# One more turn of the matrix products ahead of two of the attention's transposes and of two of RWKV's steps

### Which function is being tuned?

```python
# first block, RWKV: r, k, v and the codes are columns of one input projection
w_log = -softplus(-(w0 + tanh(wd) @ w_up)) - 0.5
decay = exp(-exp(w_log))
a  = sigmoid(a0 + wa @ a_up)
g  = sigmoid(wg) @ g_up
kk = (k * k_k).reshape(B, S, H, N)
kk = kk / maximum(sqrt(sum(kk * kk)), 1e-12)
k  = k * (1.0 + (a - 1.0) * k_a)
...                                    # the recurrence over the tokens
# second block, attention: 8 heads, each of two maps of 256 queries by 512 keys
q = axial_rope(rmsnorm(split_qk(p[..., Q_OFF:K_OFF]), q_norm_w[l]), row, col)
k = axial_rope(rmsnorm(split_qk(p[..., K_OFF:V_OFF]), k_norm_w[l]), row, col)
k_all = concatenate([k, k_c], axis=2)
s = einsum('bhqd,bhkd->bhqk', qi, k_all) * scale
p = softmax(s).reshape(B, ATTN_HEADS, 2, Q_BLOCK, Lk)
o = einsum('bhqk,bhkd->bqhd', p[:, :, 0] - lam * p[:, :, 1], v_all)
```

### What does the change do?

A turn is added ahead of the attention's transposes of the roped rows (`da_turn`) and of the probabilities (`da_probs_turn`), ahead of RWKV's first matmuls (`rw_up`: three more turns in the first token tile, one more in the second) and ahead of its transposes (`rw_turn`). No instruction is added or taken away.

```diff
                 v, shifted = base(sv, 3)
                 step("rw_shift", q=q, u=u, loaded=loaded, v=v)
-                yield
+                for _ in range(4 if t == 0 else 2):
+                    yield
                 (bank,), free, (turn,) = take(1)
                 up = tick(st)
                 sig = tick(sa)
...
                 v, made = base(sv, 5)
                 step("rw_mix", q=q, u=u, v=v, ex=ex)
+                yield
                 yield
                 yield
                 yield
...
                 v, roped = base(s.prep_v, 3)
                 step("da_rope", v=v)
                 yield
+                yield
                 bank, free, turn = spare.take()
                 bank2, free2, turn2 = spare.take()
                 turned = tick(s.prep_t)
...
                 v, d = base(dv, 3)
                 step("da_mix", t=t, e=e, v=v, lam_in=lam_in)
+                yield
                 yield
                 while a_t_free[0] is None:
                     yield
```

### Where does the old version spend its time?

How to read it: one execution, slowest core, us unless ns; L and a number is a source line. 1 busy time by engine, 2 the same in 40 slices (tenths; PEclk the granted TensorE clock), 3 DMA queues, 4 the chain that set the end, 5 groups by cost and what they waited for, 6 DMA issues and landing times. The chain is left out here.

```text
span 3147.3 us, 32819 instructions
## 1 busy us (share of the span) xinstructions
PE 2845.3 (90%) x12732; PEld 2285.8 (73%) x12732; DVE 2225.7 (71%) x2950; ACT 1344.4 (43%) x1674; POOL 132.8 (4%) x196
## 2 busy tenths in 40 slices
PE   2679989886999998999889998989998999999999
PEld 2568768765787777777667876767876888888887
DVE  6868587666777987888677667776766765555656
ACT  2333243233544444444555445554445444444443
POOL 0020111010000000000000001110000000000000
PEclk9889989888999999999999999999999999999999
DMA  8886476576666765766657985556875765555554
GB/s 346 334 309 228 153 250 210 174 285 242 231 248 236 256 245 217 252 245 235 228 184 263 319 297 195 200 191 241 297 260 199 255 226 187 181 182 186 187 187 147
DMA packets 140251, 732.21 MB, mean 233 GB/s; under 512 B 17408, under 2 KB 19264, under 8 KB 78784
## 3 DMA queue, kind: packets, MB, share of 16 engines
q1 hardware_dynamic: 72384, 504.92, 44.1%
q10 hardware_dynamic: 57280, 189.36, 17.5%
q0 software_dynamic: 10432, 35.83, 3.4%
HBM read 708.57 MB, written 21.47 MB: 232 GB/s over the span
## 5 line engine op out<-in xcount | busy, mean ns | idle before, releaser
L2501 DVE TENSOR_TENSOR w_lo<-raw,w_hi 128x1024 fp32r<-128x1024 f32 (+1 forms) x880 | 1067.6, 1222 | 570.3 <-ACT w_hi L2237 566.5
L2237 ACT ACTIVATE w_hi<-raw 128x1024 fp32r<-128x1024 f32 (+1 forms) x880 | 921.4, 1056 | 908.8 <-PE psum L1913 872.7
L1911 PE MATMUL psum<-w_hi,act_a_hi 128*128 128x512 f32 (+1 forms) x2016 | 834.3, 414 | 87.0 <-DVE w_lo L2501 55.3
L1912 PE MATMUL psum<-w_lo,act_a_hi 128*128 128x512 f32 (+1 forms) x2016 | 812.0, 403 | 0.0
L1913 PE MATMUL psum<-w_hi,act_a_lo 128*128 128x512 f32 (+1 forms) x2016 | 811.8, 403 | 0.0
L1911 PEld LDWEIGHTS psum<-w_hi,act_a_hi 128*128 128x128 f32 x2016 | 391.2, 194 | 192.7 <-DVE w_lo L2501 67.8
L1913 PEld LDWEIGHTS psum<-w_hi,act_a_lo 128*128 128x128 f32 x2016 | 390.3, 194 | 92.0
L1912 PEld LDWEIGHTS psum<-w_lo,act_a_hi 128*128 128x128 f32 x2016 | 391.5, 194 | 83.5
L1911 PE MATMUL psum<-w_hi,act_b_hi 128*128 128x512 f32 x640 | 264.3, 413 | 5.5 <-DVE w_lo L2501 5.5
L1912 PE MATMUL psum<-w_lo,act_b_hi 128*128 128x512 f32 x640 | 257.4, 402 | 0.0
L1913 PE MATMUL psum<-w_hi,act_b_lo 128*128 128x512 f32 x640 | 256.6, 401 | 0.0
(11 more groups left out here) (443 smaller groups left out, 2729.8 us busy)
## 6 DMA issues: line engine op xcount, KB each, us to landing
raw<-w_ff SPq DMA_DIRECT2D x128, 1024.0 KB, 4.8
mod_raw<-w_mod ACTq DMA_DIRECT2D x192, 512.0 KB, 5.4
raw<-w_ffn_up SPq DMA_DIRECT2D x88, 1024.0 KB, 6.3
raw<-w_in SPq DMA_DIRECT2D x80, 1024.0 KB, 6.7
mod_raw<-w_ada ACTq DMA_DIRECT2D x128, 512.0 KB, 4.8
raw<-w_ffn_down SPq DMA_DIRECT2D x44, 1024.0 KB, 5.7
raw<-w_in_moba SPq DMA_DIRECT2D x24, 1024.0 KB, 5.9
x_res<-w_ada SPq DMA_DIRECT2D x16, 1024.0 KB, 7.4
```

The source lines that it names most:

```text
L1911: e.matmul(out, act.hi[:, k0 + k, rows], hi[:, k, :], start=first and k == 0, stop=False)
L1912: e.matmul(out, act.hi[:, k0 + k, rows], lo[:, k, :], start=False, stop=False)
L2237: e.activation(hi, src, ACT.Copy).then_inc(s.w_hi, 1)
L2501: return e.tensor_tensor(out, a, b, op)
```

### How fast was the old version?

| | |
|---|---|
| median of 3 runs | 3146.07 us (3142.31 to 3147.82) |
| the profiled execution's own time | 3149.18 us |
| span of the profiled execution | 3147.3 us |
| PE busy (matmul) | 2845.3 us, 90% |
| DVE busy | 2225.7 us, 71% |
| ACT busy | 1344.4 us, 43% |
| mean granted TensorE clock | 0.96 of full speed |

### What happened to the run time?

| | before | after |
|---|---|---|
| median of 4 runs | 3146.95 us (3142.31 to 3149.5) | 3105.18 us (3104.61 to 3113.07) |
| the profiled execution's own time, its span | 3149.18, 3147.3 us | 3104.91, 3103.0 us |
| PE busy | 2845.3 us | 2831.0 us |
| DVE, ACT busy | 2225.7, 1344.4 us | 2225.1, 1344.2 us |

A forecast was written before the change was run, and what follows sets the result against it. PE bound by its own order, standing at matmuls with unready operands. Attention 27 plus RWKV 15 gave 42 us, taken as 36 for waits turning into w_lo waits: 3146 - 36 = 3110 us, range 3090 to 3132.

The forecast's parts named there:

- 6 were taken off: Whole kernel: freed waits often turn into waits for w_lo, so the summed gain of 42 us was taken as 36.
- The bound: Attention, 285 us: PE idle 45 us, held by its order at matmuls with unready operands; no other engine full.
- The attention's term: Transposes of roped rows (19.3 us of waits) and probabilities (16.6): three quarters of 35.9 us gained, 27 us.
- The longest waits: Attention's transposes: waits up to 3.9 us outlast an added turn of 2.7 us or more, so not all is gained.
- RWKV's term: RWKV's transposes (12.2 us of waits) and first matmuls (loads' 12.3 and 4.2 us): 15 us gained of 28.7.
- that exchange: RWKV's first matmuls: DVE waits for the same load, so part of the 10.0 us wait returns as w_lo wait.
- Products enough stand behind them: Streams end later, the attention by 18 groups, but enough products follow that later need of results shouldn't run them dry.
- The rival: Attention head of exactly 16 groups: PE waits for scores and weight halves, about 3150 us; within 0.2% 0.07, slower 0.05.

### Why was the prediction right, and which of its steps were not?

The forecast was 3110 us; the kernel took 3105.18 against 3146.95 before, a ratio of 0.9866. The main cause is that PE no longer stands still at two transposes of the differential attention: with the attention's two turns alone the kernel was 51 us faster (0.9837, 0.9823 to 0.9852), and with RWKV's turns alone it was not faster at all (1.0002, 0.9987 to 1.0017). That the total came out well is luck in part, since errors of opposite sign met: the attention was put at 27 us and gave 51, RWKV was put at 15 and gave nothing, and 6 were taken off for waits that would turn into others.

**The bound was read rightly.** That PE in the attention is held up by its own order and not by a full engine is what the trace shows over the same 80 halves of weights in both kernels (350.6 us long before, 298.4 after): with no instruction changed, PE's idle time fell from 44.6 to 9.4 us.

**The attention's term was too small, 27 us for 51.** Two things were wrong in it. First, only three quarters of 35.9 us of waits were counted, for fear that a faster PE would meet weight halves not yet made; but though DVE was then busy for 81% of the stretch, as forecast, the waits for `w_lo` in it were 5.5 us before and 5.0 after, and the idle time fell by all of 35 us. The longest waits, up to 3.9 us, were thought longer than a turn; those for the roped rows are gone all the same and those for the probabilities are 1.8 us in all. Second, the sum had no term for the clock. In the stretch, PE's busy time fell from 306 to 289 us for the same matmuls, 17 us, as the mean granted clock rose from 0.94 to 0.99: before, PE stood still again and again, mostly for 1 to 4 us, and the granted clock was 1.2 GHz for 41 us of the stretch in all; after, for 7 us. Against other executions with the attention as before, busy for 301 to 306 us there, it is 12 to 17 us. The Trainium skill, page "TensorE: Matmul & The Clock Gate", section "HAM oscillation — how this bites in real kernels", tells of matmul time lost to the lower clock on top of the waits that cause it; this case's traces agree, with 12 to 17 us beside 35.

**RWKV's term, 15 of 28.7 us, was wrong: it brought nothing.** Its 12.2 us of waits for `rw_mu` were taken to be those ahead of the transposes that got a turn. They were not: those transposes had no idle time ahead of them in the kernel before, and all four waits belonged to the transposes of RWKV's finished rows, which read the same tile. Its 16.5 us of waits for loads did shrink, to 5.9, but the waits for weight halves in the same stretch grew from 21.5 to 37.0 us. The forecast named that exchange, DVE waiting for the same load in its own order, and counted it for too little: the first tile's wait of 10.0 us for its load came back as one of 9.1 us for weight halves, and in all the waits for halves grew by more than those for the loads shrank.

**"Products enough stand behind them" was false for RWKV.** It held for the attention. But RWKV's buffers are asked for after group 208 of six matmuls, where the mixed rows are loaded into them, earlier than its results are. The added turns move its end from group 204 to 216, so its last four turns run with no product between them, and PE stands still for 18 us in three waits. Where those loads got other buffers, and the gap was closed, the changed kernel took 3092.55 us (0.9801, against 0.9866 with the gap), 20 us less by the ratios, 7 of which that edit brings without the change too; the other 14 (give or take 9) are the gap's price, or about 5 by the medians. Against the kernel before the gap costs little: with RWKV only started six turns later, the same gap appeared and the kernel took the same time as before (1.0007, 0.9988 to 1.0026). The traces give a reason: before, PE waited 20.3 us around that place too, for retention's loads, for RWKV's finished rows and (as I take it; the profile names no releaser) for the mixed rows, and the changed kernel's 21.1 us stand in their stead.

**The rival did not come.** That a head of 16 groups, in step with the products, would make new waits for scores and weight halves was given as the way to the other side. The plan has the 16 groups (14 before), but after the change the waits at the scores' matmuls were 0.2 us, and in the attention those for weight halves as before.

What stays open: whether RWKV's turns gain about 5 us once the gap is closed, and whether they cost anything with the gap (by the ratios the full change is 0.3% above the attention's turns alone, by the medians 2.5 us, and RWKV's turns alone are level with the kernel before); the intervals settle neither. The turn ahead of the roped rows was not run alone: its 29 us are what is left of 51 after the 22 (0.9931, 0.9906 to 0.9955) of the turn ahead of the probabilities.

### What carries over to other kernels?

Where an engine stands still in its own order with nothing full beside it, one more step of cover can bring more than the waits that it removes, because the matmuls between them get the full clock back: here 35 us of waits and 12 to 17 of clock. Before adding cover, find which instruction the wait belongs to, not just which tile, and ask whether the producer is itself waiting for the same thing; if it is, the wait only moves. And count the plan to the first place that asks for the stream's buffers, not only for its result.

Being ahead at some point of a trace isn't a gain as long as work was put off to behind that point: compare at places where both kernels have done the same work.

### What did the runs show of the hardware?

Fifteen waits of at most 3.9 us (35.9 us in all) in the attention's stretch of 350 us went with a mean granted clock of 0.94 there (0.94 to 0.96 in the four traces with the attention as before); with them gone it was 0.99 in all three, though one longer wait, 5.5 us before and 5.0 after, stayed. The waits needn't be long for it: in the kernel before no wait of PE between 1890 and 2015 us was over 3.1 us, and yet the clock was 0.93 over this window and 0.84 in a part of it, where the waits were 1.8 and 3.0 us (both lines of before; the engines in the same order as above):

```profile
1890.00:2015.00 125.00, 110.37 (x493) 84.01 (x492) 89.24 (x164) 68.01 (x104) 15.31 (x23) 0.93 0.58 197
1945.00:1970.00 25.00, 20.17 (x76) 14.45 (x75) 17.30 (x33) 12.24 (x20) 3.52 (x5) 0.84 0.43 140
```

The kernel before also varied between 3139 and 3164 us in the later runs, where its first four stayed within 8 us, so a difference of 10 us between two profiled executions says little here. The clock goes with it in part: of its 36 later executions the eight fastest had a mean granted clock of 0.963, the eight slowest one of 0.959.
